# Two transformer blocks on one core: waits taken out of five stages, x in four quarters, first products from the high parts

### What is the reference?

```python
# first block
h = h + 0.5 * swiglu(rmsnorm(h, ffn1_norm), ffn1_w_gu, ffn1_w_down)        # 11 steps
u = rmsnorm(h, mix_norm)
qa, ka, va, qb, kb, vb, qi, ki, wi, g = split(u @ w_in)
qa, ka, qb, kb = (rmsnorm(z.reshape(S, 8, 64), gain_z) for z in (qa, ka, qb, kb))
out_a = dsa_attention(qa, ka, va, qi, ki, wi, bias_dsa)    # top 64 of the keys
out_b = moba_attention(qb, kb, vb, bias_moba)              # 8 heads of 64
h = h + (g_a * (out_a @ w_branch_dsa) + g_b * (out_b @ w_branch_moba)) @ w_out
h = h + 0.5 * swiglu(rmsnorm(h, ffn2_norm), ffn2_w_gu, ffn2_w_down)
# second block, two layers
for i in range(2):
    a = rmsnorm(h, norm_mix[i])
    h = h + (mla_mixer(a) if i == 0 else stick_breaking_mixer(a))          # 8 heads of 128
    h = h + mem_cross_attn(rmsnorm(h, norm_cross[i]), rmsnorm(mem, norm_mem[i]))
    h = h + square(relu(rmsnorm(h, norm_mlp[i]) @ w_in[i])) @ w_out[i]     # 8 steps
return rmsnorm(h, norm_final)
# stick breaking, of scores z with key < query only:
#   a = exp(log_sigmoid(z) + sum over later keys of -softplus(z));  o = a @ v
```

### Which lines change?

- Start: x arrives in four quarters of 256 columns in place of three parts, each issued between two weight chunks; each quarter is turned on PE one chunk ahead of its products. The first three chunks are split tile by tile, and the first products run high by high, then low activations, then low weights, with a wait ahead of each kind.
- MoBA and DSA: the queries are kept twice, scaled by gains of which one half is zero (once for even, once for odd heads), and the scores take all 128 partitions. The second copy lies where ot_h and ot_l are written later. ACT makes the squares of the first q unit that DVE made.
- MLA: the filler steps of the memory keys come one group earlier.
- The two MLPs: the split of the first weight chunk comes ahead of the root of the norm on ACT and DVE; the turning of the first hidden rows comes ahead of the next chunk's split.
- Stick breaking: two scores run ahead of the first filler, the load of ACT's table and the first mask come earlier, the split of one chunk later; DVE gives the exponent of a group before it softens the next; steps of the key filler are moved, and its turning goes to other banks.
- End: the root is one ACT square root with one correction on DVE; three of the four blocks are scaled by ACT, the fourth by DVE alone in one instruction, without POOL.

```diff
+        with nc.sbuf_tensor("q_odd_b", [P, 4, S], F32) as q_odd_b:
+            pass
         ot_h = sb("ot_h", [P, KC, S], F32R)
+        with nc.sbuf_tensor("q_odd_a", [P, 4, S], F32) as q_odd_a:
+            pass
         ot_l = sb("ot_l", [P, KC, S], F32R)
+        q_odd = [q_odd_a, q_odd_b]
...
-                        if fresh and t == 0 and k == 1 and self.name == "ffn1":
-                            take_chunk(pe, self.n0)
                         last = mm3(bankA[t], xt_h[:, k, t * P:(t + 1) * P], xt_l[:, k, t * P:(t + 1) * P],
                                    s, pos + j, TW, k == 0, k == KC - 1)
                     if ks[-1] == KC - 1:
                         last.then_inc(self.up_full, 1)
                 return last
+
+            def first_tensor(self, pe, c):
+
+                n = self.n0 + c
+                if c == 3:
+                    tables.tensor(pe)
+                for j, k in enumerate((2 * c, 2 * c + 1)):
+                    cols = slice(j * TW, (j + 1) * TW)
+                    by_tile = c < 3 and j == 0
+                    pe.wait_ge(*((tile_hi, c + 1) if by_tile else (w_hi, n + 1)))
+                    pe.wait_ge(xt_hi, c + 1)
+                    for t in range(NT):
+                        nc.tensor.matmul(bankA[t], xt_h[:, k, t * P:(t + 1) * P], whi[:, n, cols],
+                                         start=k == 0, stop=False)
+                    pe.wait_ge(xt_lo, c + 1)
+                    for t in range(NT):
+                        nc.tensor.matmul(bankA[t], xt_l[:, k, t * P:(t + 1) * P], whi[:, n, cols],
+                                         start=False, stop=False)
+                    pe.wait_ge(*((tile_lo, c + 1) if by_tile else (w_lo, n + 1)))
+                    for t in range(NT):
+                        last = nc.tensor.matmul(bankA[t], xt_h[:, k, t * P:(t + 1) * P], wlo[:, n, cols],
+                                                start=False, stop=k == KC - 1)
+                        if k == KC - 1:
+                            last.then_inc(self.up_full, 1)
+                    if k < 3:
+                        norm_tensor(pe, self.name, (k + 1) // 2, ((k + 1) % 2,))
+                used(last, n)
...
             def step_scalar(self, act, i, n):
+                if i == 1 and not self.gated:
+                    self.turned_scalar(act, 1)
...
+                if not self.gated:
+                    next_hi(act, self.n0)
                 rms_scalar(act, self.name)
                 if self.gated and self.name != "ffn1":
                     nc.scalar.preload_act_table(ACT.Silu)
-                next_hi(act, self.n0)
-                act.wait_ge(rs_ready, RMS_AT[self.name])
+                if self.gated:
+                    next_hi(act, self.n0)
+                    act.wait_ge(rs_ready, RMS_AT[self.name])
+                else:
+                    act.wait_ge(ms_ready, RMS_AT[self.name])
...
-                    if self.name == "ffn1" and c < 2:
-                        cols = (slice(S, TW), slice(TW, D))[c]
+                    if self.name == "ffn1" and c < 3:
+                        cols = slice((c + 1) * S, (c + 2) * S)
                         sp.dma_start(h[:, :, cols], dram["x"][:, :, cols]).then_inc(x_in[c + 1], 16)
...
+            def first_squares(self, act, unit):
+
+                for t in range(NT):
+                    act.wait_ge(self.evac, NT * unit.u + t + 1)
+                    nc.scalar.activation(lg[:, t], self.nat_of(unit, t), ACT.Square).then_inc(self.squares_in, 1)
...
+                    elif unit.odd is not None:
+                        for half, to in enumerate((unit.to[:, unit.base:unit.base + 4, s], unit.odd[:, :, s])):
+                            g = unit.gains + half
+                            last = nc.scalar.activation(to, bank, ACT.Copy, scale=gain[:, g:g + 1])
...
+                    if self.norm == "sb" and unit is self.units[-1]:
+                        nc.scalar.preload_act_table_set("natural_log_exp_and_others")
...
+                    if self.select and unit.u == 0:
+                        self.first_squares(act, unit)
...
-                for filler, step in fill_steps(self.fillers, -1):
-                    filler.tensor(pe, step)
                 for s, value in self.need:
                     pe.wait_ge(s, value)
                 self.score(pe, 0)
+                self.score(pe, 1)
+                for filler, step in fill_steps(self.fillers, -1):
+                    filler.tensor(pe, step)
                 for g in range(H2 + 1):
-                    if g + 1 < H2:
+                    if 1 <= g < H2 - 1:
...
+                    if g == H2 - 1:
+                        self.soften(dve, g)
...
-                            out=pt[:, g % 2, 0:S + P], in0=lg[:, g % 2, 0:S + P], scalar=0.0,
-                            in1=pt[:, g % 2, 0:S + P], op0=ALU.max, op1=ALU.add).then_inc(self.soft, 1)
+                        self.exponent(dve, g - 1)
+                    if g < H2 - 1:
+                        self.soften(dve, g)
                     if g + 1 < H2:
                         self.mask(dve, g + 1)
+                    if g == 0:
+                        next_lo(dve, self.last_chunk)
...
+                    if self.attend:
+                        self.attend.mask(dve, 0)
...
+                nc.scalar.preload_act_table(ACT.Sqrt)
+                self.squares(act, 0, 0)
+                self.squares(act, 0, 1)
+                self.first_root(act, 0)
+                self.row(act, 0, 0)
+                self.row(act, 0, 1)
+                self.squares(act, 1, 0)
+                self.squares(act, 1, 1)
+                self.first_root(act, 1)
+                self.row(act, 1, 0)
...
+                own(dve, dve_own, nc.vector.scalar_tensor_tensor(out=x, in0=ms[:, p:p + 1], scalar=EPS,
+                                                                 in1=ms[:, p + 1:p + 2], op0=ALU.add, op1=ALU.add))
+                nc.vector.reciprocal(newton[:, 0:1], x).then_inc(self.inverse, 1)
+                own(dve, dve_own, nc.vector.tensor_scalar(half, x, -0.5, None, ALU.mult))
+                dve.wait_ge(self.rooted, t + 1)
+                own(dve, dve_own, nc.vector.scalar_tensor_tensor(out=step, in0=y, scalar=half, in1=y,
+                                                                 op0=ALU.mult, op1=ALU.mult))
+                nc.vector.scalar_tensor_tensor(out=y, in0=step, scalar=1.5, in1=y, op0=ALU.add, op1=ALU.mult)\
+                    .then_inc(rs_ready, 1)
...
-                self.rows(dve, 1)
+                dve.wait_ge(rs_ready, RMS_AT["final"] + 1)
+                nc.vector.scalar_tensor_tensor(out=v[:, 1, self.cols(1)], in0=h[:, 1, self.cols(1)],
+                                               scalar=rms("final", 1), in1=self.gains[:, self.cols(1)],
+                                               op0=ALU.mult, op1=ALU.mult).then_inc(self.by_vector, 1)
...
-                            half = slice(64 * (hd % 2), 64 * (hd % 2) + 64)
                             k4 = 4 * b + hd // 2
+                            q = q_odd[b][:, hd // 2] if hd % 2 else qt[:, k4]
...
-                                qk=[(qt[half, k4, t * P:(t + 1) * P], kt[half, k4, 0:keys])],
+                                qk=[(q[:, t * P:(t + 1) * P], kt[:, k4, 0:keys])],
...
-                            (4, 5, 6, 7, 7, None, None, 8), bankT)
+                            (3, 4, 5, 6, 6, None, None, 7), bankT)
...
-                            (3, 4, 5, 6, 6, 7, 7, 8))
+                            (3, 4, 5, 6, 6, 8, 8, 8, 7), bankA)
...
-            pair_scalar(act, "ffn1", 0)
-            first_hi(act, 0)
-            first_hi(act, 1)
-            pair_scalar(act, "ffn1", 1)
-            split_hi(act, 1)
-            split_hi(act, 2)
-            norm_scalar(act, "ffn1", 1)
+            for part in range(3):
+                pair_scalar(act, "ffn1", part)
+                first_hi(act, part)
+            pair_scalar(act, "ffn1", 3)
...
-            wake(2)
-            norm_tensor(pe, "ffn1", 0, (1,))
+            wake(3)
```

More of the change, by code:

```diff
@@ L54 @@
 QG_A, KG_A, QG_B, KG_B, QG_L, KG_L = 96, 97, 98, 99, 100, 103
-NGAIN = 105
+QZ_A, QZ_B = 105, 107
+NGAIN = 109
 def weight_plan():
@@ L209, in host_arrays @@
     columns += [x["mla_g_q_2"][0].reshape(-1, P).T, x["mla_g_kv_2"][0].reshape(-1, P).T]
+    for n in ("q_norm_dsa", "q_norm_moba"):
+        g = x[n][0]
+        columns += [np.concatenate([g, np.zeros_like(g)])[:, None], np.concatenate([np.zeros_like(g), g])[:, None]]
     out["gains"] = np.ascontiguousarray(np.concatenate(columns, axis=1))
@@ L285, in build @@
         ident_in = sem("ident_in")
-        x_in = [sem(f"x_in{part}") for part in range(3)]
-        first_tile = sem("first_tile")
+        x_in = [sem(f"x_in{part}") for part in range(4)]
+        tile_hi = sem("tile_hi")
+        tile_lo = sem("tile_lo")
         blanks = sem("blanks")
@@ L360, in split_lo, with first_hi, first_lo @@
```

(109 more changed lines are left out.)

47 lines of the change are left out of this document (23 added, 24 removed).

### Where does the old version spend its time?

One profiled execution on the slowest core, in us unless ns is written; L12 is line 12 of the kernel. 1 busy time (PEld: TensorE's weight loads), 2 busy tenths in 40 slices (PEclk: granted clock), 3 DMA queues, 4 the chain that ended last, 5 costly groups with the idle time before them and its releaser, 6 DMA issues.

```text
span 1286.8 us, 16763 instructions
## 1 busy us (share of the span) xinstructions
PE 1264.4 (98%) x6734; PEld 1081.5 (84%) x6734; DVE 764.2 (59%) x1077; ACT 650.5 (51%) x836; POOL 18.1 (1%) x22
## 2 busy tenths in 40 slices
PE   9999999999999999999999999999999999999997
PEld 7888888888888888888888799999887887999896
DVE  6555549787575555447764675554654655754544
ACT  6454437564455454437844464443555745643432
POOL 0000000001000000000000000000000000000001
PEclk9999999999999999999999999999999999999999
DMA  8755546554433755534723275554474332665540
GB/s 289 287 187 182 196 143 219 212 163 139 172 131 126 241 183 185 196 132 159 253 96 115 83 258 174 190 196 131 164 260 166 102 111 82 232 204 178 187 131 33
DMA packets 39213, 221.72 MB, mean 172 GB/s; under 512 B 4485, under 2 KB 5141, under 8 KB 23648
## 3 DMA queue, kind: packets, MB, share of 16 engines
q1 hardware_dynamic: 36672, 214.20, 48.2%
q0 software_dynamic: 1024, 4.22, 1.0%
q10 hardware_dynamic: 1440, 2.22, 0.7%
HBM read 219.55 MB, written 1.07 MB: 171 GB/s over the span
## 4 chain that ended last, share of the span: by engine, by line
PE 88%; DVE 7%; ACT 3%; issue 1%; DMA 1%; SPq 0%; ACTq 0%; DVEq 0%
PE ps L394 22%; PE ps L396 22%; PE ps L395 22%; PE ps L603 4%; PE ps L602 4%; PE ps L601 4%; DVE wlo L359 3%; PE ps L1367 2%; PE ps L1389 2%; PE ps L428 1%; PE ps L959 1%; ACT whi L351 1%; PE ps L1376 1%; PE ps L634 1%; DMA w_raw<-ffn_first 1%
## 5 line engine op out<-in xcount | busy, mean ns | idle before, releaser
L359 DVE TENSOR_TENSOR wlo<-w_raw,whi 128x2048 fp32r<-128x2048 f32 (+4 forms) x244 | 468.2, 1926 | 380.9 <-ACT whi L351 380.6
L351 ACT ACTIVATE whi<-w_raw 128x2048 fp32r<-128x2048 f32 (+4 forms) x244 | 393.5, 1618 | 416.7 <-PE ps L396 312.5
L394 PE MATMUL ps<-whi,xt_h 128*128 128x512 f32 (+3 forms) x784 | 308.3, 393 | 2.5 <-DVE xt_l L494 1.7
L396 PE MATMUL ps<-whi,xt_l 128*128 128x512 f32 (+3 forms) x784 | 302.6, 386 | 0.0
L395 PE MATMUL ps<-wlo,xt_h 128*128 128x512 f32 (+3 forms) x784 | 301.9, 385 | 0.0
L394 PE MATMUL ps<-whi,ot_h 128*128 128x512 f32 x594 | 235.3, 396 | 0.6 <-DVE ot_l L786 0.6
L396 PE MATMUL ps<-whi,ot_l 128*128 128x512 f32 x594 | 231.8, 390 | 0.0
L395 PE MATMUL ps<-wlo,ot_h 128*128 128x512 f32 x594 | 231.6, 390 | 0.0
L394 PEld LDWEIGHTS ps<-whi,xt_h 128*128 128x128 f32 x784 | 147.3, 188 | 36.2 <-issue 6.9
L396 PEld LDWEIGHTS ps<-whi,xt_l 128*128 128x128 f32 x784 | 147.2, 188 | 29.6
L395 PEld LDWEIGHTS ps<-wlo,xt_h 128*128 128x128 f32 x784 | 147.5, 188 | 27.1
(11 more groups left out here) (212 smaller groups left out, 874.0 us busy)
## 6 DMA issues: line engine op xcount, KB each, us to landing
w_raw<-ffn_mid SPq DMA_DIRECT2D x80, 768.0 KB, 4.3
w_raw<-mlp_mid SPq DMA_DIRECT2D x56, 1024.0 KB, 4.9
w_raw<-w_qkv SPq DMA_DIRECT2D x12, 1024.0 KB, 5.1
w_raw<-w_sb_qkv SPq DMA_DIRECT2D x12, 1024.0 KB, 4.9
w_raw<-w_xkv SPq DMA_DIRECT2D x8, 1024.0 KB, 5.0
w_raw<-ffn_first SPq DMA_DIRECT2D x8, 512.0 KB, 4.6
w_raw<-w_gate_b SPq DMA_DIRECT2D x4, 1024.0 KB, 4.9
w_raw<-w_gate_a SPq DMA_DIRECT2D x4, 1024.0 KB, 4.9
```

What stands on the lines that cost most here:

```text
L351: nc.scalar.activation(whi[:, s, 0:tiles * width], w_raw[:, s, 0:tiles * width], ACT.Copy).then_inc(w_hi, 1)
L359: nc.vector.tensor_tensor(wlo[:, s, 0:tiles * width], w_raw[:, s, 0:tiles * width], whi[:, s, 0:tiles * width].bitcast(F32), ALU.subtract) ...
L394: nc.tensor.matmul(acc, hi, whi[:, s, c], start=start, stop=False)
L396: return nc.tensor.matmul(acc, lo, whi[:, s, c], start=False, stop=stop)
```

### How long did it take before?

| what | value |
|---|---|
| time, median of 3 runs | 1288.24 us (1288.05 to 1289.49) |
| profiled execution | 1288.64 us, span 1286.8 us |
| PE busy | 1264.4 us (98%), 6734 matmuls |
| DVE, ACT, POOL busy | 764.2 us (59%), 650.5 us (51%), 18.1 us (1%) |
| DMA | 221.72 MB, mean 172 GB/s |
| granted PE clock, mean | 0.999 |

### What happened to the run time?

New time over old: 0.9887, so faster.

| what | before | after |
|---|---|---|
| time, median | 1288.58 us (4 runs) | 1274.06 us (4 runs, 1273.90 to 1274.31) |
| ratio | 1 | 0.9887 (95% interval 0.987 to 0.9904) |
| span of the profiled execution | 1286.8 us | 1271.8 us |
| PE busy, not busy | 1264.4, 22.4 us | 1258.0, 13.8 us |
| DVE, ACT busy | 764.2, 650.5 us | 759.2, 656.0 us |

The kernel became 14.5 us faster; the spans differ by 15.0 us. Only 8.6 us of that is idle time of PE. The other 6.4 us were counted as busy, although no product was left out (6736 matmul records against 6734). The prediction was worked out from 1288.24 us, the median of three runs.

A forecast was written before the change was run, and what follows sets the result against it. PE was taken to bound the kernel, busy 1264.4 of 1286.8 us. Terms 2.4 + 0.9 + 1.7 + 1.0 + 1.8 + 1.0 + 1.7 = 10.5 us, less 1.5 us for returning waits, gave 1279.2 us, range 1275.5 to 1284.0.

The forecast's parts named there:

- stick breaking: Stick-breaking stage: of 2.9 us PE idle in 52 us, 1.8 us goes, 1.5 us of it the wait for xt_l behind fillers.
- the scores: Mixer scores: using 128 partitions in place of 64 saves 2.4 us, on a stage where PE never idles.
- the 1.5 us taken off for waits that come back: Whole kernel: removed PE waits partly return as others, the ring of weights being close behind; 1.5 us off the gain.
- The start: Kernel start: PE idles 2.15 of 22 us and the first product waits for its low part; 1.0 us comes back.
- MLA attention: PE's waits for DVE's scaled weights, 2.9 us: about 1 us goes as MLA fillers close one gap; cross attentions keep theirs.
- 0.2 us for each of the twelve groups of heads: Mixer scores: four instructions take 1.06 us on 64 partitions, 0.86 on 128; over twelve groups this gives 2.4 us.
- Waits in the projections and the MLPs: First normalised unit's wait, 0.9 us, goes; two issue waits at MLP starts, 1.4 us, go with about 0.3 more.
- the 1.5 us behind the filler: Stick breaking: PE's wait for xt_l behind the fillers, 1.5 us, which two scores now fill.
- End: Tail: 3.2 us from sum of squares to scaling shrinks by 1.7 us, with ACT's root and POOL out of DVE's way.
- the 1.4 for which the prediction named no row: Kernel end: the ACT root with one correction needs about 1.4 us.
- The strongest way to end slower: Query copies and squares delay ACT's projection splits, stick breaking's moved chunk arrives late: 7 us each, 1293 us; slower 0.04.

### Why was the prediction right or wrong?

The prediction was 1279.2 us, 1275.5 to 1284.0. That is 9.0 us less than before. The kernel became 14.5 us faster; 1274.06 us lies 1.4 us below the range. The direction was right, and so was the reason, fewer interruptions of PE and a shorter tail, at every place but the start. The sum failed in two ways. Five of its terms were too small by 5.4 us together, stick breaking most of all (1.8 us forecast, 3.7 measured), then the scores (2.4 and 3.6); and the 1.5 us taken off for waits that come back did not come. The start, 1.0 us forecast and nothing measured, failed in its mechanism, and made up for part of the others' error.

**Main cause of the measured outcome.** PE sets the time from its first product to its last and now has fewer interruptions. The 15.0 us by which the spans differ are 3.7 us in stick breaking, 3.6 us from scores on 128 rows, 2.8 us at the starts of the two MLPs, 1.8 us in MLA attention, 1.7 us behind the last product, 1.3 us in the projections, and nothing at the start. Three of these were tested by undoing, 9.4 us of the 14.5: with the scores on 64 rows again the kernel took 1277.6 us, with the squares and the MLP order put back 1278.0 us, with the beginning of stick breaking put back 1275.9 us, against 1274.06 us. MLA attention, the end of stick breaking (1.7 us of its 3.7) and the tail, 5.2 us together, are read from the two traces alone; there the cause is not shown by a run.

**Scores, 2.4 us forecast, 3.6 measured.** The step "0.2 us for each of the twelve groups of heads" compared four score records on 64 rows with four on 128 and left out what lies at their edges. With the scores alone back on 64 rows the kernel lost 3.5 us, and with only half of each group's scores there it lost 4.1 us: the cost belongs to going over to 64 rows and back, not to the instructions. It is 0.35 us for each of ten groups. Two further groups, scored back to back, cost only 0.1 us together, as some of their products on the two halves of the partitions start at the same time. The Trainium skill, "TensorEngine Tiling (Array Packing)", Key Properties, says that a change of tiling mode drains TensorE. The traces fit this if a product on 64 rows counts as such a mode, which they do not show by themselves: the loader is idle for 0.33 us behind the 64-row scores, and at neither edge does a weight load start ahead of its product.

**Waits in the projections and the MLPs, 0.9 and 1.7 us forecast, 1.3 and 2.8 measured.** The prediction took the idle times as the profile lists them. With these parts put back, listed waits of 2.9 us came back and the kernel lost 3.95 us (4.2 us of span). At each wait the overlap of consecutive products is lost too: at 752 us of the kernel before, 0.93 us were lost for 0.70 us of listed idle time. The Trainium skill, "TensorE: Matmul & The Clock Gate", Step-by-step: what each phase is for, says that the drain of one product overlaps the fill of the next in a stream; the trace agrees, with starts 0.12 us apart for records of 0.28 us, whose ends are modelled.

**MLA attention, 1.0 us forecast, 1.8 measured.** PE's waits for the attention weights scaled on DVE fell from 2.9 to 1.2 us. The only one that lay in this stage, 1.7 us, went as a whole, where the prediction let it go in part; the four that are left are those of the cross attentions, which the prediction kept.

**Stick breaking, 1.8 us forecast, 3.7 measured.** The prediction counted the 1.5 us behind the filler and little more. With the beginning of the stage put back the kernel lost 1.9 us, so the beginning alone was worth the forecast. The step that failed is that the end of the stage stood in this term with 0.3 us at most. There 1.7 us were won: before the change PE waited 0.58 us for DVE's exponents (pt) and 0.55 us for ACT's nat, and the trace of the changed kernel has neither wait. Which of the moves at the end did it was not isolated.

**Start, 1.0 us forecast, 0.0 measured: the step whose mechanism failed.** "The first product waits for its low part; 1.0 us comes back." The first product does start earlier, at 7.74 us against 8.77, but the first product of step 1, the second of the FFN's eleven steps, starts at 22.34 us in the changed kernel and at 22.32 us before. That one is set by a chain: squares on ACT, root on DVE, low split of 1.76 us, gated rows. The root begins when it did (17.58 and 17.65 us). PE only waits longer for it, 1.01 us against 0.17 us. With two of the root's three Newton steps left out and row tile 0 finished first, 1272.4 us were measured, against 1273.6 us with the tile order alone. The 0.9 us by which step 1 begins earlier in its trace are still there at 391 us, and the span is 0.8 us shorter.

**End, 1.7 us forecast, 1.7 measured.** The size is right, in part by luck: from the sum of squares to the scaling 1.14 us pass and not the 1.4 for which the prediction named no row, and the scaling itself takes 0.75 us and not 0.49. Of the 2.06 us won ahead of the scaling, 0.88 us are the first instruction, which no longer runs beside POOL. No run took the parts of the tail one by one.

**"I take off 1.5 us" for waits that come back.** None did that mattered: the one wait that grew is that of the start (0.17 to 1.01 us), and its cost is the start's whole gain, counted there already. The strongest way to end slower, that the doubled copies of the queries hold up ACT, did not come: they raised ACT's busy time in the projections from 47.2 to 51.6 of 80 us, while PE's went from 78.98 to 79.94: ACT had the room.

### What carries over to other kernels?

Measure what an interruption costs by the distance between the starts of products around it, less the usual distance; the idle time listed is less, here by 0.1 to 0.4 us each time. Look at weight loads at the edges between products of different row counts: where they start together with their product, padding the short operand with zeros can pay, and the number of changes counts, not the number of products between them. A run that takes both halves of the partitions one behind the other may lose next to nothing, as the 0.1 us of the first two groups here. Before crediting an earlier start of the first products, find the first wait behind them whose releaser did not move.

### What did the runs show of the hardware?

- A run of products on 64 partitions between products on 128 cost 0.33 to 0.40 us, with 4 products of 256 columns or 8 of 128 in it alike, and half the heads on 64 rows cost as much per group as all of them.
- Products on partitions 0 to 63 and on 64 to 127 that follow each other without others between them can start within 0.01 us of each other (three pairs in a run of sixteen), where products on the same rows start 0.11 us apart.
- Products of 256 columns on the split operands (high and low parts) follow each other every 0.12 us in these traces, those of 512 columns every 0.23 us, with records of 0.28 and 0.39 us. So an interruption can stand in no list of idle time: none of the 3.6 us won in the stage of the 64-row scores was idle time of PE, and 6.4 of the 15.0 us in all came out of time that was counted as busy.
- A DVE instruction on 128x1 took 1.04 us while POOL worked on 128x512 tiles, 0.60 us in the changed kernel beside one such tile (from 1260.62 us), and 0.16 us with POOL idle. In both slow cases it ended within 0.02 us of POOL's recorded end (1281.06 and 1261.91 us).
